# Split slabs of three projections sum into one region of a PSUM bank

## The edit

66 slabs join the set `ONE`: slabs 5 to 36 of layer 1's w_in (32), slabs 18 to 32 of w_kv (15), and slabs 4 to 22 of the last layer's w_in (19, the queries from the fifth on and the first seven of z).

```diff
 ONE = (set(range(RAMP)) | {_j for _l in range(2) for _j in range(J_OUT[_l] + 1, J_MLP[_l])}
        | {_j for _l in range(2) for _j in range(J_MLP[_l] + SIDE, J_MLP[_l] + 128)}
        | set(range(RAMP, J_OUT[0])) - set(IN_DIRECT)
+       | set(range(J_IN[1] + SIDE + 2, J_OUT[1])) | set(range(J_KV + 18, J_KV + 33)) | set(range(J_FOX + 4, J_FOX + 23))
        | set(range(J_Z + 2, J_GLU)) | set(range(J_GLU + 1, J_Y2 + 1)) | set(range(J_Y2 + 2, J_KV))
        | set(range(J_KV + 5, J_KV + 18)) | set(range(J_FOX + 23, J_Y3 + 1)) | set(range(J_Y3 + 2, N_SLABS))) - IN_TWO
```

## What the kernel has to compute

```python
proj = h @ w_in                    # layer 1 of the first block: 37 slabs of 128 columns
kvf = rmsnorm(h, g_kv) @ w_kv      # 33 slabs; slabs 17 to 32 are the values
qz = rmsnorm(h, g_pre) @ w_in      # the last layer: 16 slabs of queries, 16 of z
```

## The kernel as it stood

| | |
|---|---|
| median of 3 runs | 3150.74 us (3147.99 to 3151.17) |
| profiled execution: its own time, span | 3149.74 us, 3147.9 us |
| TensorE busy (matmul) | 3070.7 us, 98% of the span |
| VectorE busy | 2404.6 us, 76% |
| ScalarE busy | 1529.7 us, 49% |
| TensorE's granted clock, mean | 0.992 of full speed |

### One profiled run, no edit

One profiled execution on the slowest core, in us unless ns is written; L12 is line 12 of the kernel. 1 busy time (PEld: TensorE's weight loads), 2 busy tenths in 40 slices (PEclk: granted clock), 3 DMA queues, 4 the chain that ended last, 5 costly groups with the idle time before them and its releaser, 6 DMA issues.

```text
span 3147.9 us, 61784 instructions
## 1 busy us (share of the span) xinstructions
PE 3070.7 (98%) x26577; PEld 2929.1 (93%) x26577; DVE 2404.6 (76%) x2965; ACT 1529.7 (49%) x2232; POOL 0.2 (0%) x4
## 2 busy tenths in 40 slices
PE   5999999999999999999999999999999999999999
PEld 3889989999999988989999999999899999999998
DVE  7888989788888788876887666687688767556764
ACT  2465654343434566666534444445433556434454
POOL 0000000000000000000000000000000000000000
PEclk7999999999999999999999999999999999999999
DMA  9878869999989645655678666895555554654453
GB/s 409 336 290 331 326 249 345 342 337 349 337 334 352 249 162 210 229 216 186 229 288 310 216 229 241 284 306 202 218 182 189 215 188 156 215 179 160 148 188 121
DMA packets 137025, 791.05 MB, mean 251 GB/s; under 512 B 20081, under 2 KB 38641, under 8 KB 46001
## 3 DMA queue, kind: packets, MB, share of 16 engines
q1 hardware_dynamic: 119714, 769.33, 67.2%
q10 hardware_dynamic: 17040, 17.76, 1.6%
HBM read 769.28 MB, written 17.76 MB: 250 GB/s over the span
## 4 chain that ended last, share of the span: by engine, by line
PE 52%; DVE 2%; ACT 1%; issue 1%; ACTq 0%; DVEq 0%
PE bk L436 52%; DVE wl L1639 1%; PE bk L440 0%; ACT wh L948 0%; DVE pr L1639 0%; DVE HX L1647 0%; DVE Hst L1639 0%; DVE X L1639 0%; DVE xl L1639 0%; DVE ss L1639 0%; DVE tmp L1639 0%; DVE qa L1647 0%; DVE xn L1639 0%; DVE p L1639 0%; ACT ln L948 0%
## 5 line engine op out<-in xcount | busy, mean ns | idle before, releaser
L1639 DVE TENSOR_TENSOR wl<-raw,wh 128x2048 fp32r<-128x2048 f32 (+2 forms) x482 | 1093.1, 2268 | 325.5 <-ACT wh L948 322.4
L436 PE MATMUL bk<-HX,wh 128*128 128x256 f32 (+1 forms) x8058 | 1106.5, 294 | 3.3 <-ACT wh L948 3.1
L948 ACT ACTIVATE wh<-raw 128x2048 fp32r<-128x2048 f32 x477 | 912.0, 1912 | 354.7 <-PE bk L436 311.4
L436 PEld LDWEIGHTS bk<-HX,wh 128*128 128x128 f32 x8058 | 1022.9, 188 | 54.6 <-ACT wh L948 3.7
L436 PE MATMUL bk<-HX,wl 128*128 128x256 f32 x4560 | 568.4, 277 | 3.8 <-DVE wl L1639 3.8
L436 PEld LDWEIGHTS bk<-HX,wl 128*128 128x128 f32 x4560 | 542.0, 188 | 4.9 <-DVE wl L1639 4.8
L436 PE MATMUL bk<-hb,wh 128*128 128x256 f32 (+1 forms) x3916 | 487.8, 282 | 0.1
L436 PEld LDWEIGHTS bk<-hb,wh 128*128 128x128 f32 x3916 | 468.0, 188 | 8.2 <-issue 0.3
L1647 DVE SCALAR_TENSOR_TENSOR raw<-raw,cb 128x2048 f32<-128x2048 f32 x192 | 437.7, 2285 | 14.9 <-DMA raw<-in_w_ada 14.8
L436 PE MATMUL bk<-hb,wl 128*128 128x256 f32 x2048 | 253.6, 276 | 0.0
L436 PEld LDWEIGHTS bk<-hb,wl 128*128 128x128 f32 x2048 | 242.2, 188 | 0.0
(11 more groups left out here) (313 smaller groups left out, 2584.3 us busy)
## 6 DMA issues: line engine op xcount, KB each, us to landing
raw<-in_w_ada SPq DMA_DIRECT2D x192, 1024.0 KB, 6.9
raw<-in_w_up SPq DMA_DIRECT2D x128, 1024.0 KB, 6.5
raw<-in_w_down SPq DMA_DIRECT2D x128, 1024.0 KB, 5.5
raw<-in_w_in SPq DMA_DIRECT2D x66, 1024.0 KB, 5.4
raw<-in_kv_w SPq DMA_DIRECT2D x33, 1024.0 KB, 4.8
raw<-in_w_out SPq DMA_DIRECT2D x32, 1024.0 KB, 5.1
raw<-in_s_w_in SPq DMA_DIRECT2D x32, 1024.0 KB, 4.9
raw<-in_fox_w_in SPq DMA_DIRECT2D x32, 1024.0 KB, 4.9
```

Source lines behind the costliest of these rows:

```text
L436: return e.matmul(o_, l_, r_, start=start, stop=stop, skip_group_check=True)
L948: return e.activation(o_, i_, f, **kw)
L1639: return e.tensor_tensor(o_, a_, b_, op)
```

## Forecast, written ahead of the run

TensorE's time per slab was taken as the bound: 15 x 0.18 + 19 x 0.16 + 32 x 0.16 = 10.9 us saved, all on the path to the end. Predicted 3140 us, with 3135 to 3146 us for 8 cases in 10.

## Measured

About level: a run takes 0.20% more time than it did.

The kernel after takes 3154.72 us (median of 20, 3151.41 to 3159.89), the kernel before 3148.23 us in the same comparison: ratio 1.0020, 95% interval 1.0014 to 1.0027. The change is slower, by 6.5 us; the forecast was 3140 us.

A forecast was written before the change was run, and what follows sets the result against it.

The forecast's parts named there:

- What bounds it: In the changed slabs TensorE sets the pace, busy 98% of the span; ScalarE's and VectorE's work does not count.
- The feared late release of a bank by ScalarE: In w_in, ScalarE alone releases banks late, holding up TensorE: 0.4 us in each of 32 slabs, time 3153 us.
- the additions that VectorE loses: In the 66 changed slabs, VectorE's additions, 0.42 us each, go; they were off the path, so no gain.
- The price of a changed slab: A changed slab takes 3.62 us for its high part and 1.82 us for its low, read off an existing one-region slab.
- The row that the prediction read for the values: In w_kv's values, a slab with 9 wide and 14 narrow instructions takes 3.80 us in its high part.
- The cost of a wide instruction: In a slab's high part, nine wide instructions cost about 0.02 us more each than eighteen narrow ones.
- What the sum left out: The sum covers only the 66 changed slabs, 0.16 to 0.18 us each, 10.9 us; no other gain expected.

## Looking back

### Why the prediction was wrong

**The main cause.** TensorE runs a series of 256-column (narrow) products, each with a weight load of its own, at one of two paces: 113 or 118 ns from start to start, at the same granted clock of 1.00. A slab of narrow products alone that begins behind other work of TensorE (transposes, scores, small products) falls nearly always into the slower, as 59 of 61 did after the change, and keeps it to its end: 3.85 us for the high part and 1.89 us for the low, 5.74 us. With nine wide instructions (512 columns) in its high part such a slab mostly, in 38 of 61 cases before, had the faster pace in its low part: 3.77 + 1.82 = 5.59 us in the queries. So the change made these slabs 0.15 us longer where it should have made them 0.16 us shorter; in the values, mostly at the slower pace before too, it was 0.04 us. Shown by three runs: with narrow products but the sum in two halves and VectorE's addition kept, the slabs took 5.75 us and the kernel 1.0037 (1.0024 to 1.0050) of before; with the transposes between the values' slabs left out, these fell from 5.74 to 5.44 us at once; and one slab of z given back its wide instructions brought those behind it from 5.65 to 5.44 us. The trace before agrees: each of the 14 narrow slabs that directly followed a slower slab kept the slower pace, and all ten wide slabs in that place came back to the faster. From before to after, the 66 slabs with the waits in them took 4.6 us longer in all in the traces, and the ten unchanged slabs behind them 2.1 us.

**What bounds it: right in the main.** TensorE sets the time there, and neither ScalarE's copies nor the bank's release mattered. The feared late release of a bank by ScalarE is nowhere a wait of TensorE in the changed stages. But the prediction put the additions that VectorE loses at nothing. In the trace TensorE's waits for split weights and for `qa` in w_in fell from 3.0 to 1.2 us, and the first three slabs of layer 1's w_out, which follow, took 18.39 instead of 20.85 us. With narrow products and the additions kept, the stretch from the third changed slab of w_in to the end of those three took 229.86 us, against 225.86 to 227.48 us in the four traces without the additions. As the clock fell there in some of these traces and not in others, what the additions alone were worth isn't shown.

**The price of a changed slab: wrong, and the step that failed.** The prediction took 3.62 + 1.82 = 5.44 us from a slab of w_kv's keys with the same 48 instructions; measured were 5.74 us. In the keys slab follows slab with nothing between, so the faster pace goes on; 61 of the 66 slabs follow other work. The instructions were the same and the neighbours were not. The trace before had slabs of `ONE` behind other work, in layer 0's w_in: 19 of 21 ran their low parts at the slower pace. The row that the prediction read for the values, too, was one of three in fifteen with the faster low part.

**The cost of a wide instruction: wrong.** The 0.16 us for nine wide instructions was read off slabs that differ in two things, the wide instructions and the start behind other work. Before the change some wide slabs of w_in follow another slab directly, such as this one:

```profile
1375.38 3.81 PE L436 MATMUL bk<-HX,wh 128*128 128x512 f32 x23
1379.02 1.98 PE L436 MATMUL bk<-HX,wl 128*128 128x256 f32 x16
```

3.64 us for its high part, against 3.62 us for 32 narrow products: nine wide instructions cost 0.02 us, not 0.16. And a changed slab that kept the faster pace behind other work, one of the few:

```profile
1336.70 3.88 PE L437 MATMUL bk<-HX,wh 128*128 128x256 f32 x32
1340.41 0.84 PE L437 MATMUL bk<-HX,wl 128*128 128x256 f32 x6
```

3.71 us, 0.06 us below the 3.77 us of a wide one in the queries. With its low part such a slab takes 3.71 + 1.82 = 5.53 us: 0.06 us less than a wide one that got back to the faster pace (5.59 us) and 0.17 us less than one that didn't (5.70 us). Even at the faster pace everywhere the change would have won some 38 x 0.06 + 23 x 0.17 = 6 us, an estimate, not 10.9.

**What the sum left out.** The pace outlives the changed slabs: the ten unchanged slabs behind them, nine of z and the first of w_out, went from 5.44 to 5.65 us, 2.1 us of the 4.45 us lost from the queries on. With w_kv's values and the queries changed alone, the kernel took 1.0019 (1.0010 to 1.0028) of before, about as slow as with the whole change (1.0020).

**The Trainium skill** (TensorE: Matmul & The Clock Gate, section Back-to-back issue gap) gives N / 2.4 + 2.5 ns as the gap of isolated products at the higher clock, 109 ns for 256 columns as an estimate from it, and says that in a stream of weight loads and products both set the spacing. The trace has 113 and 118 ns at a granted clock of 1.00, and the trace decides; no run here separates the shares of the load and the product.

**What stays open.** Why a run falls into one pace or the other isn't shown, only what precedes it and that it lasts. With w_in's slabs changed alone the kernel took 1.0012 (1.0003 to 1.0021) of before, some 4 us, which its one trace shows not in w_in but in an unchanged burst of small products; why that burst was longer is open too. Single executions differ by 2 us and more in stages that are the same, so a single trace can't settle terms of that size.

### What to carry to other kernels

Take the price of a stretch of instructions from a place with the same neighbours, not only with the same instructions: compare the starts of products one by one, and if a part that the change doesn't touch (here the 16 low products) shows two times, ask first what sets it. Before taking out an instruction that looks dearer, look at whether those behind it run faster for it. And follow a slower stretch into the unchanged work behind it.

### What was not expected of the hardware

- A run of 256-column products with a weight load for each goes at 113 or at 118 ns, evenly, and kept either over ten slabs of 48 products and more (5.44 or 5.65 us each). Products of 512 columns in its midst can bring it from the slower to the faster: of the slabs that began at the slower pace, 66 of 92 with nine of them ended at the faster one, in the trace before, and 19 of 59 with three, in the trace of the kernel with three wide instructions in each changed slab.
- A slab that starts behind other work pays once more at its start: with narrow products at the faster pace its high part took 3.71 us, 0.08 us more than one behind another slab (3.63 us).
- In a burst of several hundred small products in 18 us, which no kernel here changed, TensorE stood idle with no wait to show for it; over the whole execution such idle time was 2.6 us before, 4.1 us after and 7.7 us with three wide instructions in each slab, where the granted clock fell to 0.50 for 6.8 us right behind the burst.
